# A mixture of experts: the gate row applied by GpSimd per block instead of per token tile in the tail

## The diff under test

GpSimd multiplies a block's rows by the gate row into `y_sent` and scatters that. `y_out` is free as soon as the multiply has read it. The last block is multiplied by VectorE as it evicts it from PSUM. The gate row is made by TensorE and ScalarE in the first round instead of in the tail, where the four multiplies go. Columns are broadcast by `transpose` instead of `matmul` with the identity; in the delta rule the rows come from the summed column `g_col`, not from a product with the triangle, so that the first of them waits for that column.

```diff
--- before.py
+++ after.py
@@ -936,7 +936,7 @@
                 pe.wait_ge(first_dve, 2)
                 pe.wait_ge(nrm_root, 1)
                 for t in range(TT):
-                    last = nc.tensor.matmul(ps[:, 1, t * P:t * P + P], tok_root[:, t:t + 1].to_broadcast([P, P]), ident, start=True, stop=True)
+                    last = nc.tensor.transpose(ps[:, 1, t * P:t * P + P], tok_root[:, t:t + 1].to_broadcast([P, P]), ident)
                 last.then_inc(row_full, 1)
                 pe.wait_ge(first_dve, 6)
                 pe.wait_ge(vec_made, 1)
@@ -1062,14 +1062,14 @@
 
                 def rows(c):
                     for h in range(GH):
-                        last = nc.tensor.matmul(heads(c)[:, h], step[:, c, h:h + 1].to_broadcast([P, P]), tri, start=True, stop=True)
+                        last = nc.tensor.transpose(heads(c)[:, h], g_col[:, 0, c, h:h + 1].to_broadcast([P, P]), ident)
                     last.then_inc(rows_pe, 1)
 
                 def betas(c):
                     if c >= 2:
                         pe.wait_ge(kb_dve, c - 1)
                     for h in range(GH):
-                        last = nc.tensor.matmul(heads(4 + c % 2)[:, h], beta[:, c, h:h + 1].to_broadcast([P, P]), ident, start=True, stop=True)
+                        last = nc.tensor.transpose(heads(4 + c % 2)[:, h], beta[:, c, h:h + 1].to_broadcast([P, P]), ident)
                     last.then_inc(beta_pe, 1)
 
                 def keys(c):
@@ -1111,9 +1111,9 @@
                         scores(i + 2)
                     elif i + 2 == len(AU):
                         nc.tensor.matmul(step_sum, tri, step[:].rearrange("p t h -> p (t h)"), start=True, stop=True).then_inc(cols_pe, 1)
-                        rows(0)
                     else:
                         pe.wait_ge(cols_dve, 1)
+                        rows(0)
                         rows(1)
                     turn_out(i - 1)
                     if i + 1 == len(AU):
@@ -2859,11 +2859,14 @@
 
         y_got = place("y_got", o_raw, [P, TT, K2, D])
         fin_t = place("fin_t", o_raw + K2 * TT * D, [P, TT, D])
-        g_row = place("g_row", o_raw + K2 * TT * D + TT * D, [P, 2, D])
-        
+        g_row = place("g_row", o_raw + K2 * TT * D + TT * D, [P, D])
+        gate_row = place("gate_row", o_yhi + 2 * D, [P, D])
+        y_sent = place("y_sent", o_ylo + 3 * D, [P, D])
+        w_last = place("w_last", o_yhi + 3 * D, [P, 1])
         got = [sem(f"got{t}") for t in range(TT)]
         gain_in, g_full, fin_sq, fin_rstd, out_done = (sem(n) for n in ("gain_in", "g_full", "fin_sq", "fin_rstd", "out_done"))
-        fin = Steps(sem("fin"), "sum", "gate", "add")
+        fin = Steps(sem("fin"), "sum", "add")
+        last_w = sem("last_w")
         fin_out, fin_inv = sem("fin_out"), sem("fin_inv")
         half_full = sem("half_full")
 
@@ -2909,7 +2912,7 @@
                 for i in range(2):
                     load(final, DOWN_C + i, n, i - 2)
                 sp.wait_ge(m_used, seen(n, -3))
-                sp.dma_start(g_row[:, 1, :], IN["norm_final_2"].unsqueeze(0).partition_broadcast(P)).then_inc(gain_in, 16)
+                sp.dma_start(g_row[:], IN["norm_final_2"].unsqueeze(0).partition_broadcast(P)).then_inc(gain_in, 16)
                 sp.wait_ge(y_stored, n * 16)
                 for t in range(TT):
                     sp.dma_start(y_got[:, t], y_rows.rearrange("(k t p) d -> t p k d", k=K2, p=P)[t]).then_inc(got[t], 16)
@@ -2920,24 +2923,28 @@
 
             @block.gpsimd
             def _(pool):
-                def rows_stored(b):
+                def rows_stored(b, gate=True):
                     nc.gpsimd.tensor_copy(row_at[:, 0:1], ridx[:, bass.ds(b, 1)]).then_inc(row_set, 1)
                     pool.wait_ge(row_set, b + 1)
                     pool.wait_ge(y_made, b + 2)
+                    if gate:
+                        nc.gpsimd.tensor_tensor(y_sent[:], y_out[:], gate_row[:], ALU.mult).then_inc(y_free, 1)
+                        pool.wait_ge(y_free, b + 2)
                     nc.gpsimd.tensor_tensor(p_col[:, 2:3], p_col[:, 0:1], p_col[:, 1:2], ALU.add)
-                    nc.gpsimd.indirect_dma_start(y_rows, bass.IndirectOffsetOnAxis(ap=row_at[:, 0:1], axis=0), y_out[:], None,
+                    nc.gpsimd.indirect_dma_start(y_rows, bass.IndirectOffsetOnAxis(ap=row_at[:, 0:1], axis=0), (y_sent if gate else y_out)[:], None,
                                                  bounds_check=K2 * T - 1, oob_is_err=False).then_inc(y_stored, 16)
                     pool.wait_ge(y_stored, b * 16 + 16)
-                    nc.gpsimd.tensor_tensor(p_col[:, 3:4], p_col[:, 0:1], p_col[:, 1:2], ALU.add).then_inc(y_free, 1)
+                    nc.gpsimd.tensor_tensor(p_col[:, 3:4], p_col[:, 0:1], p_col[:, 1:2], ALU.add)
 
                 pool.wait_ge(tab_made, 1)
+                pool.wait_ge(g_full, 2)
                 with pool.Fori(0, NE - 1) as b:
                     rows_stored(b)
                 n = blocks_count(pool)
                 with pool.Fori(NE, BLOCKS) as b:
                     with pool.If(b < n):
                         rows_stored(b - 1)
-                rows_stored(n - 1)
+                rows_stored(n - 1, gate=False)
 
             @block.tensor
             def _(pe):
@@ -2984,6 +2991,9 @@
                     last = nc.tensor.matmul(tab_out.rearrange("p v b -> p (v b)"), t_hot[:, i, :], t_val[:, i].rearrange("p v b -> p (v b)"),
                                             start=i == 0, stop=i == K2 * TT - 1)
                 last.then_inc(tab_full, 1)
+                for k in range(KT):
+                    last = nc.tensor.transpose(ps[:, LB + k // 4, k % 4 * P:k % 4 * P + P], mod[:, 40 + k:41 + k].to_broadcast([P, P]), ident)
+                last.then_inc(g_full, 1)
                 with pe.Fori(1, NE) as b:
                     round_of(b)
                 n = blocks_count(pe)
@@ -2992,6 +3002,7 @@
                         round_of(b)
                 turn(n)
                 pe.wait_ge(ht_l, n)
+                pe.wait_ge(g_full, 2)
                 product(n, -2, (LB, LB + 1), ht_hi, ht_lo, 0)
                 pe.wait_ge(m_low, seen(n, -1))
                 s, rows = (MS - 1) % MS, CHUNK // (2 * T)
@@ -3001,11 +3012,6 @@
                         last = three(ps[:, LB + j, :], ht_hi[:, rows + r, :], ht_lo[:, rows + r, :], m_hi[s][:, cols], m_lo[s][:, cols],
                                      False, r == rows - 1)
                     last.then_inc(half_full, 1)
-                for k in range(KT):
-
-                    last = nc.tensor.matmul(ps[:, k // 4, k % 4 * P:k % 4 * P + P], mod[:, 40 + k:41 + k].to_broadcast([P, P]), ident,
-                                            start=True, stop=True)
-                last.then_inc(g_full, 1)
 
             @block.scalar
             def _(act):
@@ -3053,6 +3059,8 @@
                     high(1, o, 16)
                 gate(0, 1)
                 round_of(1, -3)
+                act.wait_ge(g_full, 1)
+                nc.scalar.activation(gate_row[:], ps[:, LB:LB + 2, :].rearrange("p b n -> p (b n)"), ACT.Copy).then_inc(g_full, 1)
                 act.wait_ge(tab_made, 1)
                 with act.Fori(2, NE) as b:
                     round_of(b)
@@ -3064,14 +3072,9 @@
                     high(n, o, 16 * n)
                 hidden_high(n)
                 rows_out(n - 2, seen(n - 1, 3))
-                act.wait_ge(y_free, n)
-                for j in range(2):
-                    act.wait_ge(half_full, j + 1)
-                    ins = nc.scalar.activation(y_out[:, j * T:j * T + T], ps[:, LB + j, :], ACT.Identity, scale=w_slot[:, bass.ds(n - 1, 1)])
-                ins.then_inc(y_made, 1)
+                nc.scalar.activation(w_last[:], w_slot[:, bass.ds(n - 1, 1)], ACT.Copy).then_inc(last_w, 1)
                 nc.scalar.activation(fin_s[:, 1, 0:1], eps_col, ACT.Sqrt)
-                act.wait_ge(g_full, 1)
-                nc.scalar.activation(g_row[:, 0, :], ps[:, 0:2, :].rearrange("p b n -> p (b n)"), ACT.Copy).then_inc(g_full, 1)
+
                 def token_squares(t):
                     act.wait_ge(*fin.at("add", t))
                     nc.scalar.activation(fin_t[:, t, :], x_res[:, t, :], ACT.Square, accum_out=fin_s[:, 0, t:t + 1]).then_inc(fin_sq, 1)
@@ -3166,22 +3169,25 @@
                 hidden(n)
                 low(n, -1)
                 hidden_low(n)
+                dve.wait_ge(y_free, n)
+                dve.wait_ge(last_w, 1)
+                for j in range(2):
+                    dve.wait_ge(half_full, j + 1)
+                    c = slice(j * T, j * T + T)
+                    ins = nc.vector.scalar_tensor_tensor(y_out[:, c], ps[:, LB + j, :], w_last[:], gate_row[:, c], ALU.mult, ALU.mult)
+                ins.then_inc(y_made, 1)
                 for t in range(TT):
                     a, b = y_got[:, t, 0, :], y_got[:, t, 1, :]
                     dve.wait_ge(got[t], 16)
```

(6 more changed lines are left out.)

## What the kernel has to compute

```python
def hierarchical_moe(h, ...):
    ...
    def expert_block(args):
        xb, e = args
        return jnp.dot(jax.nn.silu(jnp.dot(xb, w1[e])) * jnp.dot(xb, w3[e]), w2[e])

    y_pad = lax.map(expert_block, (h_pad, block_e)).reshape(P, D)
    ...
    y_assign = y_pad[dest_of_flat].reshape(T, TOP_K, D)
    return jnp.sum(y_assign * weights[:, :, None], axis=1)

def second_block(x, c, ...):
    ...
        x = x + g2 * y
    return rmsnorm_2(x, norm_final)
```

## Where the time went without the edit

| | before |
|---|---|
| time, median of 3 runs | 1981.45 us (1979.01 to 1982.81) |
| profiled execution, its own time | 1988.31 us |
| its span | 1986.5 us |
| PE / DVE / ACT / POOL busy | 96% / 69% / 45% / 25% of the span |
| granted TensorE clock, mean | 0.989 |
| DMA, GB/s, mean over the span | 183 |

### One profiled run, no edit

One profiled execution on the slowest core, in us unless ns is written; L12 is line 12 of the kernel. 1 busy time (PEld: TensorE's weight loads), 2 busy tenths in 40 slices (PEclk: granted clock), 3 DMA queues, 4 the chain that ended last, 5 costly groups with the idle time before them and its releaser, 6 DMA issues. The chain is left out here.

```text
span 1986.5 us, 23958 instructions
## 1 busy us (share of the span) xinstructions
PE 1915.9 (96%) x8842; PEld 1557.1 (78%) x8842; DVE 1364.7 (69%) x1452; ACT 897.0 (45%) x995; POOL 502.4 (25%) x260
## 2 busy tenths in 40 slices
PE   7999899999999999999999999999999999999993
PEld 6877787888888878778887787877887887888772
DVE  5438757666676669544055564767999988999895
ACT  3225334322323451232003224136888887887883
POOL 3520014000000005526563644600222211322220
PEclk9999999999999999999999999999999999999997
DMA  5311203656553222223332221234999999999994
GB/s 177 113 64 43 56 22 105 206 176 201 201 170 106 96 93 85 85 106 106 94 97 64 85 85 64 89 138 175 371 369 375 365 367 364 377 384 367 360 363 166
DMA packets 109626, 364.29 MB, mean 183 GB/s; under 512 B 21311, under 2 KB 23662, under 8 KB 83054
## 3 DMA queue, kind: packets, MB, share of 16 engines
q1 hardware_dynamic: 94272, 333.62, 46.8%
q10 hardware_dynamic: 10382, 25.42, 4.0%
q0 software_dynamic: 4896, 4.21, 0.6%
HBM read 353.49 MB, written 23.34 MB: 190 GB/s over the span
## 5 line engine op out<-in xcount | busy, mean ns | idle before, releaser
L3089 DVE TENSOR_TENSOR m_lo<-m_raw,m_hi 128x2048 fp32r<-128x2048 f32 x200 | 449.2, 2285 | 7.5 <-ACT m_hi L3015 7.1
L3015 ACT ACTIVATE m_hi<-m_raw 128x2048 fp32r<-128x2048 f32 x200 | 382.7, 1921 | 102.9 <-DMA m_raw<-in_w_exp_gate_dram 66.8
L264 PE MATMUL ps<-xhi,whi 128*128 128x512 f32 x936 | 374.1, 400 | 7.2 <-DVE xlo L493 3.4
L266 PE MATMUL ps<-xhi,wlo 128*128 128x512 f32 x936 | 366.0, 391 | 0.0
L265 PE MATMUL ps<-xlo,whi 128*128 128x512 f32 x936 | 365.7, 391 | 0.0
L241 POOL TENSOR_SCALAR whi<-raw 128x2048 fp32r<-128x2048 f32 (+1 forms) x55 | 105.2, 1912 | 828.1 <-PE ps L266 722.1
L243 POOL TENSOR_TENSOR wlo<-raw,whi 128x2048 fp32r<-128x2048 f32 (+1 forms) x55 | 255.0, 4637 | 4.6
L264 PE MATMUL ps<-m_hi,xt_hi 128*128 128x512 f32 x544 | 217.2, 399 | 9.0 <-DVE xt_lo L3094 7.5
L264 PEld LDWEIGHTS ps<-xhi,whi 128*128 128x128 f32 x936 | 176.5, 189 | 48.4 <-issue 9.2
L265 PE MATMUL ps<-m_lo,xt_hi 128*128 128x512 f32 x544 | 214.0, 393 | 0.0
L266 PE MATMUL ps<-m_hi,xt_lo 128*128 128x512 f32 x544 | 213.1, 392 | 0.0
(11 more groups left out here) (497 smaller groups left out, 2992.0 us busy)
## 6 DMA issues: line engine op xcount, KB each, us to landing
m_raw<-in_w_exp_gate_dram SPq DMA_DIRECT2D x68, 1024.0 KB, 6.8
m_raw<-in_w_exp_up_dram SPq DMA_DIRECT2D x68, 1024.0 KB, 6.8
m_raw<-in_w_exp_down_dram SPq DMA_DIRECT2D x68, 1024.0 KB, 6.8
raw<-in_w_in_dram SPq DMA_DIRECT2D x42, 1024.0 KB, 5.2
ada_w<-in_w_ada_dram ACTq DMA_DIRECT2D x48, 512.0 KB, 4.3
raw<-in_w_up_dram SPq DMA_DIRECT2D x16, 1024.0 KB, 5.5
raw<-in_w_down_dram SPq DMA_DIRECT2D x16, 1024.0 KB, 5.1
raw<-in_w_o_dram SPq DMA_DIRECT2D x4, 1024.0 KB, 5.2
```

The lines of the kernel that those rows point to most:

```text
L264: nc.tensor.matmul(o, lh, rh, start=start, stop=False)
L266: return nc.tensor.matmul(o, ll, rh, start=False, stop=stop)
L3015: nc.scalar.activation(m_hi[s][:], m_raw[s][:], ACT.Copy).then_inc(m_split, 1)
L3089: nc.vector.tensor_tensor(m_lo[s][:], m_raw[s][:], m_hi[s][:].bitcast(F32), ALU.subtract).then_inc(m_low, 1)
```

## Measured

The kernel needs nearly the same time, 0.45% more.

| | before | after |
|---|---|---|
| time, median of 5 runs | 1981.45 us (1979.01 to 1986.21) | 1990.98 us (1988.54 to 1993.18) |
| after / before | | 1.0045, 95% interval 1.0029 to 1.0061 |
| profiled execution / its span | 1988.31 / 1986.5 us | 1988.54 / 1986.7 us |
| DVE / POOL busy, share of the span | 69% / 25% | 71% / 38% |

The change made the kernel slower, by 0.45%. The traced execution of before happened to be slower than all five of its timed runs, and that of after the fastest of its own, so that the two spans are equal; the difference has to be read from the stages and the timed runs.

The account below looks back on a forecast made before the run. VectorE, held up by GpSimd's multiply, was to replace TensorE as the bound of the mixture's rounds. Rounds + 23 us, less 5 hidden, 2.6 in the tail and 1 for broadcasts and gate row: + 14 us, 1996 us, range 1977 to 2013.

Parts of the forecast that it names:

- the direction: Whole kernel: slower, from 1981.45 us to 1996 us; chances slower 0.72, same 0.08, faster 0.2.
- That VectorE would take over as the bound: Mixture rounds: VectorE's 15.6 us plus 2.3 us of hold make 17.9 us, + 0.7 us a round, + 23 us in 33.
- how much of the hold is hidden: Mixture rounds: where the multiply falls beside an operation reading PSUM, some 0.6 us is hidden; 5 us taken off in all.
- The tail: After the rounds: four gate multiplies leave VectorE's chain, 4.9 us; the last scatter comes 2.3 us later; net - 2.6 us.
- The broadcasts by transpose: Early on: less work for TensorE; together with the gate row's copy leaving the tail, given 1 us of gain.
- The strongest way to the other side: Mixture rounds: multiply meets VectorE's idle time and PSUM reads, TensorE stays bound, only the tail counts, 1977 us; faster 0.2.

## Afterwards

### Why the prediction was right about the direction and too high in the sum

The forecast was 1996 us, 14 us over before, in a range of 1977 to 2013 us; 1990.98 us was measured, 9.5 us over before (a ratio of 1.0045). In a second measurement it was 5 us over before (1.0024), little more than a third of the 14 us: the direction came out twice, the size didn't hold.

**The main cause.** GpSimd's multiply of 128x1024, once a block, holds VectorE up inside its subtractions from SBUF, and VectorE becomes the bound of the mixture's rounds. One subtraction rose from 2.29 to 2.58 us, 1.8 us a round, and VectorE's idle time fell from 47.5 us of 500 to 1.4 us. With the multiply alone added to the kernel before, the time was 1.0062 of it, 13 us more; with all of the change but a multiply of one column instead of 1024, 0.9948, 10 us less. So the multiply is the loss, and what else changed is a gain.

**That VectorE would take over as the bound: right.** The forecast took VectorE's work as 15.6 us of a round of 17.2 and added the time for which the multiply holds it. 15.6 + 1.8 = 17.4 us; the rounds of the three traced executions with the full multiply took 17.41, 17.43 and 17.45 us. The runs show a threshold: with half of the columns multiplied, VectorE was held 0.5 us a round and kept 1 us idle, and the time was that of one column (1975.3 and 1975.15 us). With the multiply done twice, VectorE was held 2.06 us a round more than with one and had no idle time, and a round took 19.35 us, 1.9 us more.

**The term that was mis-sized: how much of the hold is hidden.** I gave 17.9 us a round, + 23 us in 33 rounds, and took off 5 us for operations that read PSUM beside the multiply, 0.15 us a round. Measured, 2.3 us of multiply held VectorE for 1.8 us a round, so 0.5 us a round was hidden, 33 x 0.5 = 16 us instead of 5. In 26 of the 32 multiplies of the traced rounds `ht_lo`, which reads PSUM, ran beside the multiply: GpSimd's multiply waits for the subtraction that runs and gets in at its end, and VectorE's next instruction is often `ht_lo`. In 19 of them it lay wholly beside the multiply and 1.6 us were held, in 7 partly and 2.0 us were held. In the other 6 the next instruction was a subtraction, and 2.2 us were held. The forecast's 5 us amount to one multiply in four beside such an operation, at 0.6 us each. With the measured hold the sum of the rounds is 23 - 16 = + 7 us instead of + 18 us. The traces give 33 x 0.12 = + 4 us against the traced execution of before, whose rounds took 17.29 us, and + 6 to + 7 us against the kernel with only the broadcasts by transpose, whose mixture is that of before and whose rounds took 17.23 us.

**Luck in the total.** With this term put right the forecast's own sum is 7 - 2.6 - 1 = + 3 us, under both measured differences (9.5 and 5 us). The error of 11 us upwards was partly met by time that the sum doesn't have, so that 14 us came out nearer to 9.5 than its terms deserve.

**The tail: right.** The forecast was four multiplies off VectorE's chain, - 4.9 us, and the last scatter one multiply later, + 2.3 us, net - 2.6 us. From the last `hid`, VectorE's last product of the gate and up branches, to the end the traces show 44.3 us before and 41.1 and 41.2 us after, - 3.1 to - 3.2 us. The parts are - 4.7 us (the multiply alone against after) and + 1.5 us (the multiply alone against before).

**The broadcasts by transpose: no gain that can be measured.** I gave them and the moved copy of the gate row 1 us; the broadcasts at the start and in the delta rule alone took 0.9997 of before (0.9983 to 1.001).

**The strongest way to the other side** was that the multiply meets VectorE's idle time and costs nothing in the rounds, 1977 us (its own terms, - 2.6 and - 1 us, give 1978). It is what happens with half of the columns, and not with all: 1.8 us of hold was 0.2 us more than the 1.6 us of slack.

**What stays open.**

- With one column multiplied the kernel is 10 us under before (an interval of 6.5 to 14 us). 4.7 us of that is the tail, and its traced rounds are 0.07 us shorter than those of the kernel with only the broadcasts by transpose (17.16 against 17.23 us), 2.4 us in 33; the rest lies within the interval.
- The kernel with the multiply alone took 8.1 us more than the kernel after, measured beside it. The tail explains 4.6 us. In the traces 2.7 us more come from a mixture that began sooner, but its beginning varies from 1368.2 to 1371.7 us between kernels whose parts before it are the same.
- Rounds and tail together give + 1 and + 2 us in the two traces of after against the traced before, whose execution was 7 us over its median, and + 3 to + 5 us against the trace of the kernel with the broadcasts alone. The timed runs show + 9.5 and + 5 us; what 9.5 us has beyond that isn't explained.
- The earlier release of `y_out` was in every kernel with a multiply and was not tested by itself.
- It isn't shown what sets the 17.2 us of a round while VectorE has idle time. In before, from 1400 to 1900 us, TensorE is busy 494 us of the 500, the DMA engines 0.98 of the time, and ScalarE waits 90 us for weights to land.

The Trainium skill, page "SBUF — State Buffer", section "Who interferes with whom", says that a VectorE instruction with two SBUF inputs contends with a GpSimd instruction that reads SBUF, and that one with at most one SBUF input, outside the engine's two-port modes, doesn't. By that rule the trace agrees on both: `m_lo` (both inputs in SBUF) stretched to as much as 4.5 us, and `ht_lo` (one in PSUM) kept its 0.68 us beside the multiply.

### What to carry to other kernels

Before work moves to GpSimd beside a busy VectorE, add the time that GpSimd would hold VectorE up to VectorE's own work in a round, and compare with the round: what fits in VectorE's idle time was free here (0.5 us a round cost nothing), and what goes beyond is paid in every round (2.06 us more, with no idle time left, cost 1.9 us). Look in the timeline for what VectorE runs just behind the point where GpSimd gets in, since an operation with an operand in PSUM hid up to its own length there (0.6 us), and count in how many rounds it stands there (26 of 32). And compare what is saved once, 4.7 us in the tail, with what is paid in each of 33 rounds.

### What the runs showed that I had not expected

- A waiting GpSimd operation gets in when VectorE's running subtraction ends, ahead of VectorE's next subtraction: the multiply took 2.37 us in the tail, beside no subtraction, and 3.85 us on average in the rounds, its wait included.
- GpSimd's operations on a single column wait too. The one on `p_col` before the scatter took 0.19 us in the tail and 2.12 us on average in the rounds of after, and the issue of the indirect DMA 1.00 us in the tail and 2.52 us in the rounds. They don't lengthen VectorE's subtractions noticeably: with one column multiplied, these were at 2.28 us, the longest at 2.31 us.
- A hold that falls on one subtraction in six barely moves the group's mean (2.29 to 2.58 us) and not its median: 2.28 us in after, as before, with the longest at 4.51 us.
